# Neighbourhood attention: value product with V stationary, output and gate kept transposed

## What was changed

The value product takes V (128 keys x 64) as the stationary operand and the transposed probabilities (128 keys x 128 queries) as the moving one, so the output comes transposed, head 0 in partitions 0 to 63 and head 1 in 64 to 127; the two heads alternate key chunk by key chunk. The gate is projected transposed too, with the weights stationary and up to 512 tokens moving. The reciprocals are split in two bf16 parts and spread over the partitions by matmuls with the identity (unit "r"). VectorE multiplies the gate by them and then the value bank by the result, straight to UT. GpSimd's product, TensorE's transposes and ScalarE's copy are gone (unit "u"). Waits on a_u, g_u and p_u elsewhere become waits on v_o, and the loops end two steps sooner.

```diff
@@ -359,10 +357,10 @@
                     main[p * T + i] = u
             for g in range(NG):
                 end = p * T + min(4 * g + 4, T)
-                extra.setdefault(end + 1, []).append(("u", p, g))
+                extra.setdefault(end, []).insert(0, ("r", p, g))
         assert not ada
         order = []
-        for n in range(NP * T + 3):
+        for n in range(NP * T + 1):
             order += [main[n]] if n in main else []
             order += [u for u in extra.get(n, []) if u[0] != "sc1"]
...
@@ -651,22 +649,28 @@
                 for k in range(KC):
                     ins = e.matmul(ps_u[:, 0:n], lhsT=Wp(w, p)[:, k, :], rhs=hT[:, k, a:a + n], start=k == 0, stop=k == KC - 1)
                 ins.then_inc(*p_prj(l, kind, p, b))
-            elif kind in "vg":
-                w = "qkgv".index(kind)
-                pe.wait_ge(d_wp[w][p % 2], l, p)
-                tiles = na_groups(l)[b] if kind == "g" else list(range(blocks[b][0] // 128, (blocks[b][0] + blocks[b][1]) // 128))
-                for i, t in enumerate(tiles):
+            elif kind == "g":
+                a, n = na_groups(l)[b][0] * 128, len(na_groups(l)[b]) * 128
+                pe.wait_ge(d_wp[2][p % 2], l, p)
+                for k in range(KC):
+                    ins = e.matmul(ps_u[:, 0:n], lhsT=Wp(2, p)[:, k, :], rhs=hT[:, k, a:a + n], start=k == 0, stop=k == KC - 1)
+                ins.then_inc(*p_prj(l, kind, p, b))
+            elif kind == "v":
+                pe.wait_ge(d_wp[3][p % 2], l, p)
+                for i in range(blocks[b][1] // 128):
                     for k in range(KC):
-                        ins = e.matmul(ps_u[:, i * 128:(i + 1) * 128], lhsT=hT[:, k, tk(t)], rhs=Wp(w, p)[:, k, :],
+                        ins = e.matmul(ps_u[:, i * 128:(i + 1) * 128], lhsT=hT[:, k, tk(blocks[b][0] // 128 + i)], rhs=Wp(3, p)[:, k, :],
                                        start=k == 0, stop=k == KC - 1)
                 ins.then_inc(*p_prj(l, kind, p, b))
-            elif kind == "u":
-                pu = ps_u[:, 0:256].bitcast(BF16)
-                pe.wait_ge(g_u, l, p, b)
-                gg = p * len(na_groups(l)) + b
-                for i, t in enumerate(na_groups(l)[b]):
-                    ins = e.transpose(pu[:, i * 128:(i + 1) * 128], Ub[:, gg % 2, i * 128:(i + 1) * 128], identb[:, :])
-                ins.then_inc(*p_u(l, p, b))
+            elif kind == "r":
+                pe.wait_ge(v_rd, l, p, b, 2)
+                for i in range(len(na_groups(l)[b])):
+                    for part in range(2):
+                        for hp in range(2):
+                            ins = e.matmul(ps_u[hp * 64:hp * 64 + 64, i * 128:(i + 1) * 128],
+                                           lhsT=rdb[:, part, 2 * i + hp:2 * i + hp + 1].to_broadcast([128, 64]), rhs=identb[:, :],
+                                           start=part == 0, stop=part == 1)
+                ins.then_inc(*p_rb(l, p, b))
...
-            elif kind == "u":
-                pe.wait_ge(a_u, l, *unit[1:])
+            elif kind == "r":
+                pe.wait_ge(v_rb, l, *unit[1:])
...
@@ -723,20 +727,26 @@
                 if n in main:
                     na_unit_free(l, before.get(main[n]))
                     na_unit(l, main[n], ps[bank[main[n]]])
+                for unit in extra.get(n, []):
+                    if unit[0] == "r":
+                        na_unit_free(l, before.get(unit))
+                        na_unit(l, unit, ps[bank[unit]])
                 if 0 <= n - 1 < N:
                     p, i = (n - 1) // T, (n - 1) % T
                     chunks = na_tile(tiles[i])[2]
                     if i % 4 == 0 and n - 1:
                         pe.wait_ge(v_o, l, *((p, i // 4 - 1) if i else (p - 1, len(groups) - 1)))
-                    for hp in range(2):
-                        pe.wait_ge(d_pt[hp][(n - 1) % 3], l, n - 1)
-                        o = (2 * (i % 4) + hp) * 64
-                        for c, (c0, m, v) in enumerate(chunks):
-                            ins = e.matmul(ps[6][:, o:o + 64], lhsT=PT[0:m, 3 * hp + (n - 1) % 3, c * 128:(c + 1) * 128],
-                                           rhs=V[p % 2][0:m, v, hp * 64:hp * 64 + 64], start=c == 0, stop=c == len(chunks) - 1)
-                        ins.then_inc(*p_pv(l, n - 1, hp))
+                    o = (i % 4) * 128
+                    for c, (c0, m, v) in enumerate(chunks):
+                        for hp in range(2):
+                            if c == 0:
+                                pe.wait_ge(d_pt[hp][(n - 1) % 3], l, n - 1)
+                            ins = e.matmul(ps[6][hp * 64:hp * 64 + 64, o:o + 128], lhsT=V[p % 2][0:m, v, hp * 64:hp * 64 + 64],
+                                           rhs=PT[0:m, 3 * hp + (n - 1) % 3, c * 128:(c + 1) * 128], start=c == 0, stop=c == len(chunks) - 1)
+                            if c == len(chunks) - 1:
+                                ins.then_inc(*p_pv(l, n - 1, hp))
                 for unit in extra.get(n, []):
-                    if unit[0] != "sc1":
+                    if unit[0] not in ("sc1", "r"):
                         na_unit_free(l, before.get(unit))
                         na_unit(l, unit, ps[bank[unit]])
...
@@ -925,12 +934,6 @@
                 if unit[1] or unit[2]:
                     act.wait_ge(v_g, l, *((unit[1], unit[2] - 1) if unit[2] else (unit[1] - 1, len(na_groups(l)) - 1)))
                 e.activation(out=th[:, 0:n], in_=ps_u[:, 0:n], func=AF.Tanh, scale=0.5).then_inc(*a_prj(l, *unit))
-            elif kind == "u":
-                tiles = na_groups(l)[unit[2]]
-                n = 128 * len(tiles)
-                act.wait_ge(p_u, l, *unit[1:])
-                e.activation(out=UT[:, unit[1], tiles[0] * 128:tiles[0] * 128 + n], in_=ps_u[:, 0:256].bitcast(BF16)[:, 0:n],
-                             func=AF.Copy).then_inc(*a_u(l, *unit[1:]))
...
@@ -1176,7 +1179,7 @@
                 gg = unit[1] * len(na_groups(l)) + unit[2]
                 dve.wait_ge(a_prj, l, *unit)
                 if gg >= 2:
-                    dve.wait_ge(g_u, l, (gg - 2) // len(na_groups(l)), (gg - 2) % len(na_groups(l)))
+                    dve.wait_ge(v_o, l, (gg - 2) // len(na_groups(l)), (gg - 2) % len(na_groups(l)))
                 e.scalar_tensor_tensor(out=SG[:, gg % 2, 0:n], in0=th[:, 0:n], scalar=1.0, in1=ps_u[:, 0:n], op0=ALU.add,
                                        op1=ALU.mult).then_inc(*v_g(l, *unit[1:]))
...
@@ -1184,23 +1187,33 @@
             elif kind == "sc1":
                 scale1(unit[1], jobs[l][-2][1])
 
-        def na_out(l, p, g):
+        def na_den(l, p, g):
 
             tiles, groups = na_tiles(l), na_groups(l)
             nt = len(groups[g])
             gg = p * len(groups) + g
-            last = p * len(tiles) + 4 * g + nt - 1
-            dve.wait_ge(a_e, l, last, 1)
+            dve.wait_ge(a_e, l, p * len(tiles) + 4 * g + nt - 1, 1)
             if gg:
-                dve.wait_ge(v_o, l, (gg - 1) // len(groups), (gg - 1) % len(groups))
-            e.reciprocal(out=rd[:, 0:2 * nt], in_=den[:, 4 * g:4 * g + nt, :].rearrange("p a b -> p (a b)")).then_inc(*v_rd(l, p, g))
-            dve.wait_ge(v_rd, l, p, g)
-            dve.wait_ge(p_pv, l, last, 1)
-            if gg >= 2:
-                dve.wait_ge(g_u, l, (gg - 2) // len(groups), (gg - 2) % len(groups))
-            e.tensor_tensor(out=ot[:, gg % 2, 0:128 * nt].rearrange("p (a b) -> p a b", b=64),
-                            in0=ps[6][:, 0:128 * nt].rearrange("p (a b) -> p a b", b=64),
-                            in1=rd[:, 0:2 * nt].unsqueeze(2).to_broadcast([128, 2 * nt, 64]), op=ALU.mult).then_inc(*v_o(l, p, g))
+                dve.wait_ge(v_rb, l, (gg - 1) // len(groups), (gg - 1) % len(groups))
+                dve.wait_ge(p_rb, l, (gg - 1) // len(groups), (gg - 1) % len(groups))
+            e.reciprocal(out=rd[:, 0:2 * nt], in_=den[:, 4 * g:4 * g + nt, :].rearrange("p a b -> p (a b)")).then_inc(*v_rd(l, p, g, 0))
+            dve.wait_ge(v_rd, l, p, g, 0)
+            e.tensor_copy(out=rdb[:, 0, 0:2 * nt], in_=rd[:, 0:2 * nt]).then_inc(*v_rd(l, p, g, 1))
+            dve.wait_ge(v_rd, l, p, g, 1)
+            e.tensor_tensor(out=rdb[:, 1, 0:2 * nt], in0=rd[:, 0:2 * nt], in1=rdb[:, 0, 0:2 * nt], op=ALU.subtract).then_inc(*v_rd(l, p, g, 2))
+
+        def na_out(l, p, g, bank):
+
+            groups = na_groups(l)
+            n = 128 * len(groups[g])
+            a = groups[g][0] * 128
+            gg = p * len(groups) + g
+            dve.wait_ge(v_g, l, p, g)
+            dve.wait_ge(p_rb, l, p, g)
+            e.tensor_tensor(out=SG[:, gg % 2, 0:n], in0=ps[bank["r", p, g]][:, 0:n], in1=SG[:, gg % 2, 0:n], op=ALU.mult).then_inc(*v_rb(l, p, g))
+            dve.wait_ge(v_rb, l, p, g)
+            dve.wait_ge(p_pv, l, p * len(na_tiles(l)) + 4 * g + len(groups[g]) - 1, 1)
```

(47 more changed lines are left out.)

## What the kernel has to compute

```python
def na_layer(h_lat, h_ctx, w_in, rpb, w_out, need_ctx):
    q, k, v, g = jnp.split(h_lat @ w_in, 4, axis=-1)
    ...
        s_loc = jnp.einsum('bhqd,bhqkd->bhqk', q_r, k_g) + bias
        s_ctx = jnp.einsum('bhqd,bhcd->bhqc', q_r, kc)
        p = jax.nn.softmax(jnp.concatenate([s_loc, s_ctx], -1).astype(jnp.float32), axis=-1).astype(v.dtype)
        return (jnp.einsum('bhqk,bhqkd->bhqd', p[..., :kh * kw], v_g)
                + jnp.einsum('bhqc,bhcd->bhqd', p[..., kh * kw:], vc))
    ...
def na_merge(o, g, w_out):
    return (from_heads(o) * jax.nn.silu(g)) @ w_out
```

## Baseline

| what | value |
|---|---|
| time, median of 3 runs | 2858.32 us (2845.43 to 2880.98) |
| the profiled execution's own time | 2854.94 us |
| its span on the slowest core | 2853.4 us (cores from 2824.1) |
| PE busy | 2089.0 us, 73% |
| weight loads (PEld) busy | 1445.3 us, 51% |
| VectorE (DVE) busy | 1646.3 us, 58% |
| ScalarE (ACT) busy | 1468.9 us, 51% |
| GpSimd (POOL) busy | 1061.4 us, 37% |

### Its profile

One profiled execution on the slowest core, in us unless ns is written; L12 is line 12 of the kernel. 1 busy time (PEld: TensorE's weight loads), 2 busy tenths in 40 slices (PEclk: granted clock), 3 DMA queues, 4 the chain that ended last, 5 costly groups with the idle time before them and its releaser, 6 DMA issues.

```text
span 2853.4 us, 61269 instructions; the slowest of 8 cores (2824.1 to 2853.4 us)
## 1 busy us (share of the span) xinstructions
PE 2089.0 (73%) x19397; PEld 1445.3 (51%) x19536; DVE 1646.3 (58%) x3620; ACT 1468.9 (51%) x3202; POOL 1061.4 (37%) x963
## 2 busy tenths in 40 slices
PE   3767778757787887776776687776677788788674
PEld 2545556534455555554444465565345555555431
DVE  0445655659565555555595455565694566566567
ACT  0545556634455565555444465565344556566542
POOL 0235655657311110111385355556572111111139
PEclk9978988889898998987798888888898899898777
DMA  9644554465699989988844445545547989999854
GB/s 252 126 95 77 104 90 101 88 121 168 140 150 138 163 141 152 147 131 124 150 171 130 93 87 107 87 90 102 130 157 146 152 137 137 133 140 140 128 136 169
DMA packets 807354, 373.11 MB, mean 131 GB/s; under 512 B 645056, under 2 KB 760064, under 8 KB 807040
## 3 DMA queue, kind: packets, MB, share of 16 engines
q1 hardware_dynamic: 689424, 326.96, 55.1%
q0 software_dynamic: 108864, 37.96, 12.8%
q10 hardware_dynamic: 8752, 4.29, 0.6%
HBM read 219.32 MB, written 36.70 MB: 90 GB/s over the span
## 4 chain that ended last, share of the span: by engine, by line
PE 33%; DMA 18%; DVE 17%; issue 13%; ACT 6%; POOL 5%; SPq 4%; ACTq 1%; DVEq 1%; POOLq 0%
DMA arena<-arena 12%; PE psum L660 7%; PE psum L652 5%; PE psum L564 4%; PE psum L571 3%; DMA xt<-xt 3%; PE psum L735 3%; DVE t L1225 3%; PE psum L720 2%; DVE xt L1265 2%; DVE bst L1268 2%; DVE t L1230 2%; POOL xt L1346 2%; ACT arena L954 2%; PE psum L762 2%
## 5 line engine op out<-in xcount | busy, mean ns | idle before, releaser
L954 ACT ACTIVATE arena<-t,nm 128x832 bf16<-128x832 f32 (+1 forms) x544 | 512.7, 943 | 429.4 <-DVE nm L1225 176.1
L1225 DVE CUSTOM_DVE_ANT_0 t<-psum,arena 128x832 f32<-128x832 f32 x416 | 391.8, 975 | 181.9 <-PE psum L720 159.9
L1490 POOL TENSOR_TENSOR arena<-arena 128x512 bf16<-128x512 f32 (+1 forms) x72 | 86.6, 1203 | 1048.8 <-DVE arena L1201 1040.5
L735 PE MATMUL psum<-arena 128*128 128x64 bf16 (+1 forms) x3520 | 231.9, 203 | 172.9 <-DMA arena<-arena 171.4
L571 PE MATMUL psum<-arena,hT 128*128 128x256 bf16 x2304 | 308.6, 297 | 32.3 <-DVE lnb L1088 23.8
L735 PEld LDWEIGHTS psum<-arena 128*128 128x128 bf16 (+1 forms) x3520 | 181.2, 102 | 259.6 <-issue 207.1
L660 PE MATMUL psum<-arena,hT 128*128 128x128 bf16 x4480 | 305.6, 232 | 0.0
L762 PE MATMUL psum<-arena,UT 128*128 128x512 bf16 x1090 | 261.6, 396 | 55.8 <-DMA UT<-arena 28.2
L660 PEld LDWEIGHTS psum<-arena,hT 128*128 128x128 bf16 x4480 | 281.4, 105 | 15.9 <-issue 6.7
L652 PE MATMUL psum<-hT,arena 128*128 128x512 bf16 (+1 forms) x1139 | 277.3, 392 | 10.9 <-issue 9.1
L571 PEld LDWEIGHTS psum<-arena,hT 128*128 128x128 bf16 x2304 | 238.4, 105 | 88.3 <-issue 40.6
(11 more groups left out here) (133 smaller groups left out, 3706.9 us busy)
## 6 DMA issues: line engine op xcount, KB each, us to landing
adaW<-ada_w SPq DMA_DIRECT2D x81, 512.0 KB, 4.6
xs<-arena SPq DMA_DIRECT2D x54, 512.0 KB, 2.9
arena<-natab SPq DMA_DIRECT2D x32, 640.0 KB, 7.4
xt<-xs SPq DMA_DIRECT2D x35, 512.0 KB, 4.2
lnb<-rope SPq DMA_DIRECT2D x32, 512.0 KB, 5.5
xt<-xt SPq DMA_DIRECT2D x128, 128.0 KB, 4.3
arena<-na_w_in POOLq DMA_DIRECT2D x64, 256.0 KB, 8.8
arena<-arena SPq DMA_TRANSPOSE x624, 4.0
```

Of the source, the lines that this page charges most:

```text
L735: ins = e.matmul(ps[6][:, o:o + 64], lhsT=PT[0:m, 3 * hp + (n - 1) % 3, c * 128:(c + 1) * 128], rhs=V[p % 2][0:m, v, hp * 64:hp * 64 + 64] ...
L954: e.activation(out=E[:, 2 * hp + (n + 1) % 2, 0:cols], in_=Sx[:, hp, 0:cols], func=AF.Exp, scale=-1.0, bias=nm[:, (n + 1) % T, hp:hp + 1], ...
L1225: e.tensor_tensor_reduce(out=Sx[:, hp, c0:c0 + m], in0=S[hp][:, c0:c0 + m], in1=tab[:, 2 * (p % 2) + hp, tc:tc + m], scale=-1.0, scalar=3. ...
```

## Measured

The kernel now needs 0.58% less time.

The changed kernel took 2837.49 us (median of 21 runs) against 2864.3 us for the kernel before on the same chips. The ratio is 0.9942, with a 95% interval from 0.992 to 0.9965: faster by 0.6%, some 16.6 us. The profiled execution of the changed kernel had a span of 2828.0 us on its slowest core (2805.9 to 2828.0 us over the cores).

A forecast was written before the change was run, and what follows sets the result against it. It took nearly full DMA engines in the two attention layers as the bound. Some 20 us of PE less a tenth of VectorE's 75, plus 3 a tail, was put at 20 to 25 us off: 2834 us, range 2785 to 2868.

The forecast's parts named there:

- Step 1: Value matmuls per tile: 0.88 us to 0.8, or 0.45 if heads' halves run together; saves 0.3 to 1.7 us a group.
- Step 2: PE per group: gate 0.2 us less; reciprocal matmuls cost 0.5 to 1.0 us against 0.3 us for removed transposes.
- Step 3: PE has a third of the chain, so some 20 us of its 7 to 100 us gain count.
- Step 4: Attention layers: DMA nearly full (0.92, 0.94), transposes unmoved at 12% of chain; remaining gain turns into waits for them.
- Step 5: VectorE gains 1.05 us a group, 75 us in all, a tenth counting against; layers' tails give some 3 us each.
- The rival: VectorE's longer chain before value-bank release stalls PE 0.5 us in a third of tiles: near 2890 us; chance not given.

## Afterwards

### Why the prediction was right in its number, and where its steps missed

The forecast was 2834 us from 2858 us, 20 to 25 us off, within 2% with a chance of 0.8. Measured were 2837.49 us and a ratio of 0.9942 (0.992 to 0.9965), some 16.6 us off. Number, direction and range (2785 to 2868 us) held; the reason given for most of the gain did not, so the closeness of the number is in good part luck. Its sum has slips of its own. The terms given per group, 0.3 to 1.7 us and 0.2 us saved against 0.2 to 0.7 us added, make -0.2 to 1.7 us and not 0.1 to 1.4. And 20 us of PE, less 7.5 for VectorE, plus 3 for each of two tails, is 18.5 us and not 20 to 25. PE's work in the loops fell by 11.9 us, near the low end of the 7 to 100 forecast, but all of it counted in place of a third.

**The main cause, as the runs show it.** The gain comes from the order in which the 64-row matmuls stand, not from V as the stationary operand. In the unchanged kernel's traces a full matmul of the value product starts 29 ns after the one before it, but 126 to 132 ns pass whenever the row count changes from 128 to 64 or back. In 192 of 272 tiles each head ends with a chunk of 64 keys. Head by head PE goes from 128-row to 64-row matmuls and back twice in a tile; the change alternates the heads and so does it once. Its tile fell from 0.81 to 0.63 us. The kernel before with only the chunks of one head put in another order, so that the two half chunks stand side by side, fell to 0.62 us a tile and to 0.9953 of its time (0.9924 to 0.9981): the gain of the whole change without any of its dataflow. The changed kernel with its heads put back one after the other took 1.24 us a tile and 1.0106 of the time before. With the last chunk over all 128 rows, so that no switch is left inside a tile, the form before took 0.41 us a tile and 0.9928 of the time, and the changed form 0.51 us and 0.991, with loops of 1154.1 and 1155.4 us: without the switches the change brings nothing there. The granted clock does not order these kernels: in the loops it was 0.88 before and with the full last chunk, 0.90 changed, and highest, 0.92, in the slowest, the changed kernel with its heads one after the other. The Trainium skill states in "TensorEngine Tiling (Array Packing)", Key Properties, that changing the tiling mode drains TensorE. The traces agree, with the form going from 128\*128 to 64\*128 and back, and give the price: 0.20 us for a round trip with P stationary ((0.81 - 0.41)/2, and 0.62 - 0.41 = 0.21), 0.12 us with V stationary and the heads alternating (0.63 - 0.51), where the way back falls together with the way out of the column halves.

**Step 1, the value product: mis-sized, for a wrong reason.** It was said to go from 0.88 us a tile to 0.8 us, or to 0.45 us if the heads' column halves ran together. The 0.88 us, which hold the latency of the last matmul (0.81 us to the next operation), were taken as the price of 14 equal matmuls, when 12 full ones took 0.35 us and the two half ones 0.46 us. The heads' column halves did run together: in the changed kernel the two matmuls of a pair start 3 to 4 ns apart and the pairs 56 ns apart. But the full matmuls of before already ran at 29 ns each, 58 for two, so that gave nothing. And the form costs time at its ends, which the forecast had at nothing: the last matmul to the next operation took 149 ns where it had been 29, so 12 matmuls took 0.45 us in place of 0.35, and the projection ahead of a tile became 0.09 us longer (1.74 to 1.83 us for q or k). So a tile with a half chunk came down by 0.18 us, and by half of that where a projection stands ahead of it.

**Step 2, gate, reciprocals and transposes on PE: right in kind.** The gate went from 1.89 to 1.83 us (0.2 us less was forecast). The sixteen reciprocal matmuls took 0.47 us, just under the forecast 0.5 to 1.0 us. The output transposes that went had cost about 0.3 us.

**Step 3, the share that counts.** A third of PE's saving was taken, from its share of the chain. No fixed share holds. With the full last chunk PE worked 59.9 us less in the loops, and 24.9 us came off them, two fifths; with the half chunks together in the form before, 25 us less took off 18.4 (both on the same four cores), three quarters; with the heads apart 116 us more than in the changed kernel added 45.3, two fifths; and the change itself, 11.9 us less, took off 12.4, all of it. The share of the change itself is the least certain, its two numbers being the smallest.

**Step 4, the transposes: this step failed.** The forecast said that the DMA engines were nearly full, that this bounds the loops, and that the rest of PE's gain turns into waits for the transposes. There was no such rest: PE's idle time in the loops stayed (274.6 and 274.1 us) and only moved. Over the whole kernel PE's wait for the transposes went down, from 171.4 to 133.9 us, and the idle time ahead of the scores went up, from 112.6 to 143.1 us. With the transposes cut to 3/7 and the DMA share from over 0.9 to 0.60 and 0.53, the kernel before lost 5% of its loops, and the change brought nothing on top (1120.1 against 1122.8 us). Why its gain vanishes there was not isolated.

**Step 5, VectorE and the tails.** A tenth of VectorE's 75 us was set against the gain; leaving its added product out changed nothing (1166.0 against 1166.6 us in the loops). The tail of the last layer gave 2.9 us where 3 were forecast; that of layer 1 shows no gain in the stretch that holds it.

**The rival.** VectorE's longer chain ahead of the release of the value bank was to stall PE and end near 2890 us. It did not come: the value product's idle time fell from 172.9 to 134.3 us, and all but 0.4 us of the latter was a wait for a transpose. In 580 us, 5.0 us of idle time in all stood ahead of VectorE's last product for its predecessor on VectorE:

```profile
DVE UT L1216 <- DVE arena L1213: 5.0, 27, 0.5
```

What stays open is how the rest of the change balances: a longer 12-matmul tile, longer reciprocal matmuls and the 0.09 us after a projection against the tail and the relieved ScalarE and GpSimd. With full last chunks the changed kernel's PE works 25 us more in the loops than that of the kernel before, yet they are level, so something in the change gives time back; no run isolates it. Their sum is within the error, as the same two kernels show (0.9928 and 0.991, intervals overlapping).

### What to carry to other kernels

Before a product is turned round, split its time by shape: a run of 14 matmuls in which 12 take 0.35 us and the last two 0.46 us has a problem in the two. If a chunk is shorter than the array is tall and its operand is padded with zeros anyway, multiply it over the full height; here this one number gave 0.7% (0.4 to 1.0%), and took 24.9 us off the loops where the whole change took 12.4. Where that can't be done, put the short matmuls side by side, and look at what follows: ahead of an operation that has 64 rows too, neither saved anything (0.71 us in all three forms). A DMA share above 0.9 with waits on transposes is not proof of a bound by the DMA: cutting the transposes to 3/7, and the share to 0.6 or less, shortened the loops by 5%.

### What the runs showed of the hardware that was not expected

- A round trip of PE between 128-row and 64-row matmuls costs 0.20 us with 128 x 128 weights: the starts at each change are 126 to 132 ns apart in place of 29 ns for full matmuls with 64 moving columns. With 128 x 64 weights, head by head, 14 matmuls took 1.24 us against 0.60 us for 12: the change of the row count (149 and 170 ns in place of 56) also keeps the second head from running beside the first.
- Two heads in the two column halves of the array ran fully side by side: the matmuls of a pair start 3 to 4 ns apart and the pairs every 56 ns, the pace of one such matmul alone. It still gave nothing here, since two matmuls with 128 x 128 weights and 64 moving columns take 58 ns for the same product.
- An operation pays for the shape of its neighbour: the eight 512-column matmuls of q or k took 1.74 us to the next start when a 128 x 128 product followed and 1.83 us when one in column halves did, and from the last matmul in column halves to the next operation over all columns it took 149 ns in place of 29.
